# Sixteen gate tiles of a decoder layer computed with 512-column matmuls, their two halves added by VectorE

### Which function is being tuned?

```python
def hybrid_layer(x, ...):
    c_q, c_kv, k_r, n_q, n_kv, n_gate, m_gate = jnp.split(x @ w_in, offsets, axis=-1)
    ...                                   # MLA attention -> y_mla, sparse attention -> y_nsa
    g_mla, g_nsa = jnp.split(jax.nn.sigmoid(m_gate), 2, axis=-1)
    mixed = (g_mla * y_mla + g_nsa * y_nsa) @ w_out
    x = layer_norm(DEEPNORM_ALPHA * x + mixed, ln1_g, ln1_b)
    x = layer_norm(DEEPNORM_ALPHA * x + peer(x, ...), ln2_g, ln2_b)
```

### What does the change do?

The gate tiles go through `summed_tile`. ScalarE copies the right half of the bank (high weights times low activations) into `gates` and raises `gate_low`; VectorE waits for that, adds the left half, and its addition frees the bank. The additions are put into VectorE's order at sixteen places.

```diff
...
         pool_step = sem("pool_step")
         warm_step = sem("warm_step")
         stored = sem("stored")
+        gate_low = sem("gate_low")
         low_copied = sem("low_copied")
         gelu_done = sem("gelu_done")
         table_blank = sem("table_blank")
...
 
                     n, use = MG_TILE[c], MG_USE[c]
                     tile_used(l, n // SLOTS, n % SLOTS)
-                    nc.scalar.activation(gates[:, c], acc[:, use % 2, :SEQ], ACT.Identity).then_inc(acc_read[use % 2], 1)
+                    nc.scalar.activation(gates[:, c], acc[:, use % 2, SEQ:], ACT.Identity).then_inc(gate_low, 1)
                     if split:
                         tile_step(l, n)
 
...
                 for n in range(T_UQ + 3, T_MG0):
                     tile_step(l, n)
 
+                def gate_sum(c):
+
+                    dve.wait_ge(gate_low, l * N_MG + c + 1)
+                    nc.vector.tensor_tensor(gates[:, c], acc[:, MG_USE[c] % 2, :SEQ], gates[:, c],
+                                            ALU.add).then_inc(acc_read[MG_USE[c] % 2], 1)
+
                 dve.wait_ge(rstd_ready, 5 * l + R_LAT + 1)
                 n = T_MG0 - 1
                 tile_used(l, n // SLOTS, n % SLOTS)
...
                                             wide[:, tt].rearrange("p (a c) -> p a c", a=2)[:, :, :384],
                                             rstd[:, tt:tt + 1], MLA_SCALE, ALU.mult, ALU.mult).then_inc(wide_read[tt], 1)
                     tile_step(l, T_MG0 + tt)
+                    gate_sum(tt)
                 for n in range(T_B, T_UKV):
                     tile_step(l, n)
 
...
                                             ALU.mult).then_inc(wide_read[tt], 1)
                     if tt == 0:
                         tile_step(l, T_MG)
+                    gate_sum(2 + tt)
 
                 for tt in range(TT):
                     dve.wait_ge(wide_read[tt], OPEN + l * NWIDE + W_UQ + 1)
...
                         [P, HEADS, ROPE])).then_inc(k_ready, 1)
                 tile_step(l, T_MG + 1)
                 tile_step(l, MG_TILE[4])
+                gate_sum(4)
                 for tt in range(TT):
                     tr_copy(l, X_K + 2 * tt + 1, kT[:QKD, 4:8, tt * P:(tt + 1) * P], tr[:QKD, 1].rearrange("p (h t) -> p h t", h=4))
 
+                gate_sum(5)
                 tr_copy(l, X_HT + 1, hid[:, 1], tr[:, (X_HT + 1) % 2, :GROUPS * NCMP])
                 dve.wait_ge(acc_ready, l * NREADY + R_KCVC + 1)
                 b = A_KCVC % 2
...
                     nc.vector.tensor_tensor(e, e, cst[:, tt, 0].unsqueeze(2).broadcast_to(m3),
                                             ALU.subtract).then_inc(cmp_shifted, 1)
                 tile_step(l, MG_TILE[6])
+                gate_sum(6)
                 for tt in range(TT):
                     e = cs[:, tt, :, :NCMP]
                     dve.wait_ge(cmp_exp, l * TT + tt + 1)
...
                     nc.vector.tensor_tensor(e, e, cst[:, tt, 2].unsqueeze(2).broadcast_to(m3),
                                             ALU.mult).then_inc(cmp_ready, 1)
                 tile_step(l, MG_TILE[7])
+                gate_sum(7)
                 for tt in range(TT):
                     tr_copy(l, X_PC + 2 * tt + 1, pcT[:NCMP, 4:8, tt * P:(tt + 1) * P],
                             tr[:NCMP, 1].rearrange("p (h t) -> p h t", h=4))
...
                     if u + 2 < NU:
                         largest(u + 2)
                     copy_pT(u)
+                    if u + 8 < N_MG:
+                        gate_sum(u + 8)
                     if u + 1 < NU:
                         weights_out(u + 1)
                     if u >= 1 and unit(u - 1)[3] != unit(u)[3]:
...
 
                     n = MG_TILE[c]
                     acc_free(l, MG_USE[c])
-                    tile_ready(l, n // SLOTS, n % SLOTS)
-                    columns_tile(n % SLOTS, xT_hi, xT_lo, MG_USE[c] % 2)
+                    summed_tile(n // SLOTS, n % SLOTS, acc[:, MG_USE[c] % 2])
 
                 for c in range(2):
                     gate_tile(c)
```

### What does the profiler show before the change?

How to read it: one execution, slowest core, us unless ns; L and a number is a source line. 1 busy time by engine, 2 the same in 40 slices (tenths; PEclk the granted TensorE clock), 3 DMA queues, 4 the chain that set the end, 5 groups by cost and what they waited for, 6 DMA issues and landing times.

```text
span 2091.7 us, 36550 instructions
## 1 busy us (share of the span) xinstructions
PE 2032.6 (97%) x11636; PEld 1745.5 (83%) x11636; DVE 1492.7 (71%) x2958; ACT 1177.3 (56%) x2023; POOL 688.2 (33%) x646
## 2 busy tenths in 40 slices
PE   8999999999999999999999999999999999999997
PEld 6987888888887888888788878988888878888886
DVE  6657668888898655555576567688888985555556
ACT  4446456776558644544444454576765685444443
POOL 1100003777874311111120000058778561111111
PEclk9999999999999999999999999999999999999999
DMA  5654545777773466666555634567766615666674
GB/s 192 202 174 139 179 145 190 190 186 188 190 187 100 135 216 229 210 224 226 180 194 180 221 118 152 174 185 189 191 187 186 190 56 191 215 224 215 230 221 144
DMA packets 176197, 384.12 MB, mean 184 GB/s; under 512 B 48944, under 2 KB 81744, under 8 KB 176112
## 3 DMA queue, kind: packets, MB, share of 16 engines
q1 hardware_dynamic: 139632, 372.26, 53.2%
q0 software_dynamic: 36480, 10.81, 5.5%
HBM read 365.04 MB, written 17.96 MB: 183 GB/s over the span
## 4 chain that ended last, share of the span: by engine, by line
PE 87%; DVE 5%; DMA 4%; ACT 2%; issue 1%; POOL 0%; SPq 0%; POOLq 0%; DVEq 0%; ACTq 0%
PE wide L1687 35%; PE acc L1673 11%; PE wide L1673 11%; PE acc L1676 6%; PE wide L1676 5%; PE acc L1662 3%; PE acc L1663 3%; PE acc L1664 3%; PE acc L2168 3%; DMA raw<-in_front 2%; DMA gt<-table 1%; PE tr L1865 1%; ACT hi L681 1%; DVE lo L1037 1%; PE wide L2128 1%
## 5 line engine op out<-in xcount | busy, mean ns | idle before, releaser
L681 ACT ACTIVATE hi<-raw 128x1024 fp32r<-128x1024 f32 (+1 forms) x644 | 676.6, 1051 | 713.2 <-DMA raw<-in_peer_v 338.1
L1027 DVE TENSOR_TENSOR lo<-raw,hi 128x1024 fp32r<-128x1024 f32 x520 | 635.3, 1222 | 374.2 <-ACT hi L681 372.4
L624 POOL DMA_INDIRECT table<-picks,spots x256 | 454.5, 1775 | 282.2 <-DVE spots L1497 156.6
L1687 PE MATMUL wide<-hi,w_lo 128*128 128x512 f32 x1016 | 314.3, 390 | 6.8 <-DVE w_lo L1602 6.5
L1687 PE MATMUL wide<-hi,w_hi 128*128 128x512 f32 x1016 | 312.9, 389 | 0.0
L1687 PE MATMUL wide<-lo,w_hi 128*128 128x512 f32 x1016 | 312.9, 389 | 0.0
L657 POOL TENSOR_TENSOR big<-big,gt 128x128 f32 x248 | 117.7, 475 | 571.7 <-DMA gt<-table 559.9
L1673 PE MATMUL acc<-xT,hi 128*128 128x512 f32 x1024 | 256.8, 393 | 0.0
L1673 PE MATMUL wide<-xT,hi 128*128 128x512 f32 x992 | 248.4, 392 | 0.0
L1687 PEld LDWEIGHTS wide<-hi,w_lo 128*128 128x128 f32 x1016 | 189.7, 188 | 50.2 <-DVE w_lo L1602 5.2
L1687 PEld LDWEIGHTS wide<-hi,w_hi 128*128 128x128 f32 x1016 | 190.7, 188 | 39.7
(11 more groups left out here) (326 smaller groups left out, 2879.5 us busy)
## 6 DMA issues: line engine op xcount, KB each, us to landing
raw<-in_peer_u SPq DMA_DIRECT2D x256, 512.0 KB, 3.5
raw<-in_peer_v SPq DMA_DIRECT2D x254, 512.0 KB, 4.1
raw<-in_front SPq DMA_DIRECT2D x114, 512.0 KB, 3.8
table<-blank SPq DMA_DIRECT2D x16, 1024.0 KB, 7.4
gt<-table SPq DMA_DIRECT2D x254, 64.0 KB, 3.8
ln_par<-in_ln POOLq DMA_DIRECT2D x10, 512.0 KB, 5.3
raw<-in_front SPq DMA_DIRECT2D x12, 384.0 KB, 3.2
w<-in_cmp_w POOLq DMA_DIRECT2D x16, 256.0 KB, 4.1
```

The lines of the kernel that those rows point to most:

```text
L624: pool.indirect_dma_start(table[l], bass.IndirectOffsetOnAxis(spots[:, u, k:k + 1], 0), picks[:, 2, 0, u * TOPK + k:u * TOPK + k + 1], Non ...
L681: nc.scalar.activation(hi[:, s, :width], raw[:, s, :width], ACT.Identity).then_inc(hi_done, 1)
L1027: nc.vector.tensor_tensor(lo[:, s], raw[:, s], hi[:, s].bitcast(F32), ALU.subtract).then_inc(lo_done, 1)
L1687: ins = mm(wide[:, tt, 512 * h:512 * h + width], a[:, tok], w[:, off:off + width], start=first and k == 0, stop=last and k == 2)
```

### How long did it take before?

| | |
|---|---|
| time, median of 3 | 2095.61 us (2093.98 to 2096.58) |
| profiled execution: its time, its span | 2093.44 us, 2091.7 us |
| busy: PE, PEld, DVE, ACT, POOL | 97%, 83%, 71%, 56%, 33% |
| chain that ended last, by engine | PE 87%, DVE 5%, DMA 4%, ACT 2%, issue 1% |
| mean granted TensorE clock | 0.996 |
| gate copies on ScalarE (L753), 32 of them | 368 to 424 ns each |
| wait of TensorE after the second gate tile, first layer | 0.52 us, until 86.30 us |
| transfer in the chain that follows those tiles | starts at 91.87 us, 6.40 us |

### What was expected?

TensorE was taken to end last almost everywhere at each layer's front. Additions of 5.3 us a layer less 1.3 us matmul time gave 4 us, 8 us for two layers, cut to 6 us: 2101.5 us, range 2095 to 2107.

### Did it help?

Change in run time: +0.86%.

The changed kernel takes 2111.78 us, median of 5 runs (2108.05 to 2115.46); the kernel before, on the same chip, 2094.69 us (2089.41 to 2096.58). The ratio is 1.0086, with a 95% interval of 1.0074 to 1.0098: slower by some 17 us. The forecast was 2101.5 us, at most 2107 us.

A forecast was written before the change was run, and what follows sets the result against it.

The forecast's parts named there:

- the size given to the additions: VectorE's addition for each gate tile, about 0.4 us, paid for at three kinds of place: 5.3 us a layer.
- behind the second gate tile: After gate tile two, the addition stands behind a split ending at 87.6 us; TensorE resumes about 88.0: plus 1.5 us a layer.
- the hand-overs in attention: Each gate tile takes the previous one's bank, freed later: 0.6 us at four of seven hand-overs, 2.6 us a layer.
- the copies behind additions: Additions ahead of chain copies (hidden units, compressed weights, VectorE's stretch from 193 us): 1.2 us a layer.
- saving: Gate tiles on TensorE take 2.79 instead of 2.87 us: 0.08 us a tile, 2.6 us for 32 tiles.
- discount: Over both layers, some of the loss vanishes in waits that exist already: 8 us taken as 6 us.
- The hope on the other side: Gate matmuls starting on high weights before VectorE's split save more waiting than additions bring: about 2091 us; faster by over 0.2%: 0.08.

### Why was the prediction wrong, though its mechanism was right?

The forecast was 6 us slower (2101.5 us, range 2095 to 2107); measured were 17 us slower, 2111.78 us against 2094.69 us.

**The main cause.** A gate tile's bank is now freed by an addition on VectorE, which runs in program order behind other work, and TensorE stands idle until then. With the new 512-column matmuls but without the addition the kernel took 2095.32 us against 2095.04 us of the kernel before (ratio 1.0001); with the old 256-column matmuls and the addition it took 2112.85 us (ratio 1.0094). The loss belongs to the additions, and none that could be measured to the matmuls. Of the 14.2 us by which TensorE's idle time grew between the two profiles, 10.0 us are waits for the bank of a gate tile, and some 4 us waits for other work of VectorE behind the additions. This split is read from the waits; no run separates the two, as one would in which VectorE adds and ScalarE still frees the bank.

**The step that failed** is the size given to the additions, and what was then taken off it. The additions were given 10.6 us over two layers: 3.0 us behind the second gate tile, 5.2 us at the hand-overs in attention, 2.4 us at the copies behind additions. With the old matmuls, so with no saving, they cost 17.8 us (13.6 to 25.8 us by the interval). From the 10.6 us a saving of 2.6 us and a discount of 2 us were then taken off, and neither showed in the time.

**The saving on TensorE** was put at 0.08 us a tile, 2.6 us for 32. The size was right: the first gate tile went from 2.87 to 2.80 us, and one in attention from 3.06 to 3.00 us. (The forecast has 47 matmuls starting between 79.88 and 85.50 us; it is 48 starts and 47 steps, which leaves the 2.87 us as they are.) In the kernel's time no gain could be measured without the addition (between 2.5 us less and 2.7 us more than before). Both forms stream the same 6144 columns: 24 times 256, or 8 times 512 plus 8 times 256. From start to start a wide matmul takes 0.23 us and a narrow one 0.12 us, so each wide one saves only about 0.01 us over two narrow ones. TensorE: Matmul & The Clock Gate, a page of the Trainium skill, gives in its section "Wait — 56ns, not 53.3ns?" N / 2.4 GHz plus about 2.5 ns from start to start, for back-to-back matmuls of N columns at the full clock. By that rule a tile takes 2.62 us in the old form and 2.60 us in the new one, an estimate from the page; the traces' starts are 0.12 and 0.23 us apart, more than the rule's 0.109 and 0.216 us, and the difference between the forms is small in both. The hope on the other side, that beginning on the high weights before VectorE's split would take waiting away, did not come true either: the kernel without the addition had it and took what the kernel before took.

**The hand-overs in attention** were forecast well. Four of seven were to cost 0.6 us each; in the first layer TensorE waited 0.69, 0.63, 0.65 and 0.79 us at four of them. The lag, by which the same ScalarE instructions start later in the changed kernel's profile, grew by 3.2 us in each layer's attention, where 2.6 us and a part of the 1.2 us for copies had been given. It grew by 3.7 us with the old matmuls and the addition. With the eight tiles of attention in the old form it grew by 0.0 us and the kernel took 2106.48 us.

**Behind the second gate tile** 1.5 us a layer were forecast, though the forecast's own times, 86.3 and 88.0 us, are 1.7 us apart. The first layer came close: TensorE waited 2.31 instead of 0.52 us, 1.8 us more, and the lag grew by 1.6 to 2.3 us in the kernels that had the additions there. What failed here is "a layer": the second layer was never read, but taken to be the first again. The kernel before shows this there:

```profile
1121.99 0.38 PE L1848 MATMUL acc<-hi,xT 128*128 128x312 f32 x1 [0.52 <-issue]
...
1122.07 1.01 DVE L1226 TENSOR_SCALAR q_tok<-wide,rstd 128x768 f32<-128x768 f32 x1
1123.00 0.80 DVE L1037 TENSOR_TENSOR lo<-raw,hi 128x624 fp32r<-128x624 f32 x1
```

The split ends at 1123.80 us, so an addition of 0.42 us behind it ends 2.2 us after TensorE went on at 1121.99 us. VectorE has no gap ahead of this split, where the first layer has one of 0.60 us, so the first tile's addition pushes it back by another 0.3 us: an estimate of 2.6 us from the rows of the kernel before. Measured in the changed kernel were 3.17 us instead of 0.52 us. The lag grew by 4.3 us there, so the longer wait accounts for some 2.6 us of it. The lateness is not the same in every profile: with the tiles of attention, or tiles 2 to 7, in the old form the wait in the second layer was 2.31 us, and the lag grew by 4.1 and by 1.9 us; over the five kernels with these two additions it grew by 1.9 to 4.3 us. With tiles 0 and 1 in the old form the lag didn't grow there in either layer, and the kernel took 2106.56 us, some 5 us less, where 3.0 us had been forecast for the place.

**The places between** (tiles 2 to 7) were sized too small: 1.2 us a layer were given to the copies behind the additions, together with the stretch at the end of attention, and the rotation of the queries, which the additions for the third and fourth tiles also push back, was left out. TensorE's wait for the rotated queries went from 0.7 us to 1.4 us in the first layer and 2.0 us in the second. With these six tiles in the old form the kernel took 2106.46 us, some 5 us less. How much they cost differs between profiles, and goes with the granted clock. In the first layer the lag grew by -0.2 to 0.3 us in the three profiles with these additions that have 3.4 us at 1.2 GHz there, and by 0.8 and 0.9 us in the two that have 6.8 us, as the kernel before has. In the second layer it grew by 1.0 to 1.5 us in the three profiles with 3.4 us at 1.2 GHz in the stretch, as in the kernel before, by 3.6 us in the changed kernel's with 6.8 us, and by 4.3 us in the one with the tiles of attention in the old form, with 10.2 us. Whether the low clock brought that lag or came with it, no run here separates.

**The discount** failed. "Some will vanish in waits that exist already" took 8 us down to 6 us. No run shows such an absorption between the groups: putting back tiles 0 and 1, 2 to 7 and 8 to 15 returned 5.2, 5.3 and 5.3 us, 15.8 of 17.1 us, each known to some 4 us.

**The clock** was not in the sum. After the 3.17 us wait the granted clock was 1.2 GHz for 6.8 us and matmuls started 0.26 us apart. With the wait filled with matmuls it stayed at 2.4 GHz, the mean granted clock was that of the kernel before, and the kernel took 2111.36 us: the clock is not the main cause. A share of 1 to 2 us can't be excluded. Among the changed kernel's own runs the lower clock goes with the longer time (2108.05 us at 0.995, 2115.46 us at 0.992), which doesn't say which brings the other.

What stays open: the six stretches of the profile sum to 16.4 us and about 1 us is regained after them in the first layer, which fits the 15.7 us by which the span grew. How much of the second layer's 11.1 us recurs in every run is not settled; a kernel with the same additions and the old matmuls lost 7.6 us in those three stretches, and the filled one 7.4 us, and both lost some us more between there and the end.

### What carries over to other kernels?

When the release of a PSUM bank moves from one engine to another, price it by where the release stands in the new engine's program order, and not by its own length: an addition of 0.42 us turned a wait of 0.52 us into one of 3.17 us here, as it stood behind splits that waited for a transfer. Look also at what stands behind the new work on that engine: here it was the rotation of the queries. Count the columns before believing in a wider matmul: 24 x 256 and 8 x 512 + 8 x 256 are the same number, and the gain was 0.06 to 0.07 us in tiles of about 3 us. And where a kernel has several layers, read the place in each of them: here VectorE had a gap of 0.60 us ahead of the split in the first layer and none in the second.

### What did the runs show of the hardware that wasn't expected?

An idle time of 3.17 us on TensorE was followed by a stretch at 1.2 GHz, where matmuls of 312 columns started 0.26 instead of 0.14 us apart; with that wait filled by twelve matmuls of constants the clock stayed at 2.4 GHz, yet the kernel's time was the same within its interval (ratio 1.0086 both times). The length of one wait did not decide it alone: at the same place 2.31 us left the clock at 2.4 GHz in the first layer of the changed kernel, and was followed by 3.4 us at 1.2 GHz in the second layer of the kernel with the tiles of attention in the old form. A low clock in the profile is thus a place to look at, and not yet a loss.
